# Norms between the sub-layers taken half by half, and the filter tables' loads moved ahead

## The chip, the cores and the metric

The kernel runs on one core of one Trainium2 chip. The time is device microseconds of one execution. The engines are TensorE (PE in the rows: matmuls; PEld: its weight loads), VectorE (DVE), ScalarE (ACT), GpSimd (POOL) and SyncE (SP), which issues most of the transfers. Each takes its own instructions in its own order and waits for the others by semaphores.

## The reference

A four-layer diffusion backbone in fp32 over 256 latent tokens and 256 context tokens, model width 1024. Layers 0 and 3 mix tokens by full attention, layer 1 by a Hyena long convolution, layer 2 by windowed attention. Each mixer and each MLP stands between two RMS norms:

```python
u_lat = _modulate(_rmsnorm(h_lat, g[0]), m_lat[0], m_lat[1])
o_lat, o_ctx = mixer(u_lat, u_ctx, ...)
h_lat = h_lat + m_lat[2] * _rmsnorm(o_lat, g[1])
f_lat = _conv_ffn(_modulate(_rmsnorm(h_lat, g[2]), m_lat[3], m_lat[4]), *ffn)
h_lat = h_lat + m_lat[5] * _rmsnorm(f_lat, g[3])
```

The context stream goes through the same lines with its own modulation vectors in layers 0 to 2; in layer 3 it only serves as keys and values.

## The kernel before, in words

Activations lie transposed: a tile of eight chunks of 128 channels by 512 tokens (TOK), the latent tokens in columns 0 to 255 (half v = 0), the context tokens in 256 to 511 (v = 1). A projection is cut into weight tiles of 1024 by 256. To keep fp32 accuracy each operand is split in a high part and a low part, and PE does three matmuls for every product (L574 to L576: `u_hi,w_hi`, `u_lo,w_hi`, `u_hi,w_lo`). ACT makes the high part of a weight tile (`hi`, L928), DVE the low part (`lo`, L1236).

Between two sub-layers lies what this text calls a **seam**; seam k stands ahead of sub-layer k, where sub-layer 2i is layer i's mixer and 2i+1 its MLP. A seam goes like this:

- PE sums the squares of the sub-layer's output by matmuls with a matrix of ones (`o_norm`, L611 and L603), ACT takes the root.
- DVE does `residual(k-1)`: for each half one reciprocal (L1282), then for eight chunks a scaling (L1285, `normed`) and an addition to `h` (L1290).
- ACT squares each new chunk of `h` (`norm_sums`, L933) into one of two buffers `SQ`, PE sums it (`u_norm`, L603, `hi<-squares,ones`, eight sums for each half, each of them two matmuls in the rows), ACT takes the root (L937). A square has to wait until the sum two chunks earlier has read its buffer.
- DVE does `pre_norm(k)`: for each half one reciprocal (L1325), then for each chunk a scaling (L1315). ACT turns that into `u_hi` (L972), and DVE subtracts to `u_lo` (L1320).
- PE starts the next projection with `first_tiles`: two weight tiles on the latent half (2 tiles x 8 chunks x 2 column blocks x 3 = 96 matmuls of 256 columns), chunk by chunk as `u_lo` arrives, then the same two tiles on the context half. Later tiles take all 512 columns at once.

Seams 1 to 6 have a residual of both halves; in seam 7 there is only the latent half. In seam 6 the first weight tile is wanted for the latent half alone. In seam 4 the first weight tile is half as wide (24 matmuls for each half). After the residual of an even seam DVE also finishes the next layer's modulation coefficients (`finish_mod`).

The order on each engine is the order in which the code is written. Before the change PE issues all sixteen sums of a seam ahead of the first tile, and DVE does the residual of both halves ahead of the norm of either.

The Hyena layer needs filter tables. `load_filter` issues 13 transfers from POOL's queue (L1702), whose first writes a scratch tile shared with the squares and therefore waits for the last `u_lo` of seam 2 (`u_part(2, 1, KT - 1)`). PE's `filter_stage(0)`, behind the first two tiles of that layer, waits for all 13 (`tab_in`).

Of the kernel before, what the change touches and what calls it, by code (L numbers as in the profile page):

```python
# [17 lines left out]
ALU = mybir.AluOpType  # L18
# [3 lines left out]
P = 128  # L22
# [153 lines left out]
def build(nc, a, out):  # L176

    es = ExitStack()
    with es:
# [40 lines left out]
        modv = place("modv", [P, 2, NMOD * KT])  # L220
        coef = place("coef", [P, 2, 4, KT])
        small = place("small", [P, 6, 5, 2])
# [10 lines left out]
        def region(*items):  # L233

            got, at = [], M0
            for name, shape, off in items:
# [16 lines left out]
            ("dft", [P, 2, 6 * P], None), ("h_sum", [P, 2, D], None), ("h_diff", [P, 2, D], None),  # L253
            ("decay", [P, 2, D], None), ("f_w4", [P, D], None), ("f_w", [P, 4 * FW], None), ("f_b", [P, 3], None))
        YS, VX, IF = region(("y_spec", [P, 2, 4, 512], 4 * (16 * TOK + 5 * D + 12 * P)),
                            ("x1v_tok", [P, 2, 2, 512], None), ("idft", [P, 4, SEQ], None))
# [257 lines left out]
        def _(pe):  # L514
# [75 lines left out]
            def first_tiles(n, q, sub, widths):  # L590

                V = UV[sub]
                for v in range(V):
                    ts = [t for t in range(2) if v * SEQ < widths[t]]
                    for t in ts:
                            tile(n + t, q + t, (v + 1) * SEQ, UH, UL, True, True, s0=v * SEQ,
                                 arrive=(lambda k, v=v: pe.wait_ge(*u_part(sub, v, k))) if t == ts[0] else None,
                                 done=(v + 1) * SEQ >= widths[t])
# [15 lines left out]

            def u_norm(k):

                for v in range(UV[k]):
                    for c in range(KT):
                        sum_squares(SQH[k] + KT * v + c, bank[6 + v][:, 0:SEQ], c == 0, c == KT - 1)
# [15 lines left out]
            pe.wait_ge(par_ready, 2)  # L635
            u_norm(0)
            pe.wait_ge(silu_ready, 1)
# [130 lines left out]
            def filter_stage(t):  # L768

                if t < 3:  # L770
                    if t == 0:
                        pe.wait_ge(tab_in, TAB_AT[1])
                        pe.wait_ge(mod_final, 3)
                        mm(bank[6][0:FW, 0:SEQ], FWT[0:FEMB, 0:FW], FA[0:FEMB, 0, :], start=True, stop=True).then_inc(f_mm, 1)
                    else:
                        pe.wait_ge(f_sin, t)
                        w = FW if t == 1 else 2 * FW
                        mm(bank[6][0:w, 0:SEQ], FWT[0:FW, t * FW:t * FW + w], FA[0:FW, t % 2, :], start=True,
                           stop=True).then_inc(f_mm, 1)
# [74 lines left out]
            for i in range(DEPTH):  # L854
                N = NL[i]
                if i > 0:
                    u_norm(2 * i)
                n0, q0 = FIRST["in", i], PAIR0["in", i]
# [35 lines left out]
                o_norm(2 * i)  # L894
                u_norm(2 * i + 1)

# [22 lines left out]
        def _(act):  # L919
# [22 lines left out]

            def norm_sums(k):

                for v in range(UV[k]):
                    s = slice(v * SEQ, (v + 1) * SEQ)
# [15 lines left out]
            def pre_norm(k):  # L962

                if k > 0:
                    norm_sums(k)
                shift = 3 * KT * (k % 2)
                for v in range(UV[k]):
                    s = slice(v * SEQ, (v + 1) * SEQ)
                    for c in range(KT):
# [26 lines left out]
            for c in range(KT):  # L996
                act.wait_ge(x_turned, c + 1)
                f(H[:, c, :], bank[c % 4], ACT.Copy).then_inc(h_loaded, 1)
            norm_sums(0)
            for r in range(8):  # L1000
# [219 lines left out]
        def _(dve):  # L1220
# [33 lines left out]
            def finish_mod(i, part):  # L1254
# [10 lines left out]
                for v in range(2):  # L1265
# [4 lines left out]
                    if c1 == W:  # L1270
                        tt(coef[:, v, 1, :], m[2], g[1], ALU.mult)
                        stt(coef[:, v, 2, :], m[4], 1.0, g[2], ALU.add, ALU.mult)
                        ins = tt(coef[:, v, 3, :], m[5], g[3], ALU.mult)
                ins.then_inc(mod_final, 1)
                dve.wait_ge(mod_final, i + 2 if i else part + 1)

            def residual(k, O):

                dve.wait_ge(root_ready, ROOT["o", k] + 1)
                for v in range(OV[k]):  # L1280
                    s = slice(v * SEQ, (v + 1) * SEQ)
                    link(nc.vector.reciprocal(RMS_O[:, s], RMS_O[:, s]))  # L1282

                    def scaled(c):
                        stt(TC[:, c, s], O[:, c, s], coef[:, v, 1 + 2 * (k % 2), c:c + 1], RMS_O[:, s], ALU.mult,  # L1285
                            ALU.mult).then_inc(gated, 1)
# [12 lines left out]
            def pre_norm(k):  # L1299

                shift = 3 * KT * (k % 2)
                if k > 0:
                    dve.wait_ge(h_added, R0[k - 1] + KT * OV[k - 1])
                else:
                    for v in range(2):
# [5 lines left out]
                for v in range(UV[k]):  # L1311
                    s = slice(v * SEQ, (v + 1) * SEQ)

                    def scaled(c):
# [238 lines left out]
            for i in range(DEPTH):  # L1553
# [9 lines left out]
                for t in range(4):  # L1563
                    lo(n0 + t + 2)
                    for k in mods_at(n0 + t):
                        mod(k)
                residual(2 * i, OM)
                pre_norm(2 * i + 1)
# [32 lines left out]
                for t in range(12):  # L1601
                    lo(n0 + t + 2)
                    for k in mods_at(n0 + t):
                        mod(k)
                residual(2 * i + 1, OF)
                if i + 1 < DEPTH:
# [9 lines left out]
        def _(pool):  # L1616
# [72 lines left out]
            def load_filter():  # L1689

                pool.wait_ge(*u_part(2, 1, KT - 1))
                for dst, src in ((FA[0:FEMB, 0, :], a["k_zt"]), (FWT[0:FEMB, 0:FW], a["b_f_w1"][0]),
                                 (FWT[0:FW, FW:2 * FW], a["b_f_w2"][0]), (FWT[0:FW, 2 * FW:3 * FW], a["b_f_w3"][0]),
# [83 lines left out]
```

## Time and profile before

| what | value |
|---|---|
| median of 3 runs (lowest to highest) | 2417.85 us (2417.57 to 2419.88) |
| the profiled execution's own time | 2420.38 us |
| its span in the trace | 2418.5 us |
| mean granted TensorE clock | 0.971 of full speed |
| PE busy | 2272.2 us, 94% of the span |
| DVE busy | 1594.0 us, 66% |
| ACT busy | 924.2 us, 38% |
| POOL busy | 269.1 us, 11% |

Busy time of PE counts pipelined matmuls and is no measure of how fast they go. What matters for the change are the seams: what PE waits for there, and at which clock it goes on. An idle time in brackets stands with the instruction that ended it, and names the engine and the tile that it waited for.

### The profile page before, as it was taken

Reading aid. Unit: us, or ns where it says so; the run is one execution under the profiler, and the core shown is the slowest. Engines: PE = TensorE matmul, PEld = TensorE weight load, DVE = VectorE, ACT = ScalarE, POOL = GpSimd, SP = SyncE. Lnnn points to the kernel's source line nnn. Section 1 sums busy time; section 2 is a strip of 40 time slices with the busy share of each in tenths; the row PEclk is TensorE's granted clock in tenths of the full one; section 3 lists DMA queues with packets and bytes.
Section 4 is the critical chain, followed back from the end, with each engine's and each line's share of the span. In section 5 each row is a group of like instructions: output and inputs, shape, how many; then the busy total and the mean of one; then the engine's idle time right before and its main releaser. Section 6 shows DMA issues by size and latency. Waiting matters only on the chain.

```text
span 2418.5 us, 29957 instructions
## 1 busy us (share of the span) xinstructions
PE 2272.2 (94%) x11897; PEld 1843.6 (76%) x11897; DVE 1594.0 (66%) x2844; ACT 924.2 (38%) x1373; POOL 269.1 (11%) x273
## 2 busy tenths in 40 slices
PE   6999899999988988899999989998999999898998
PEld 4867688888866755688888867476888886767997
DVE  2425887777865533787777864868777776755554
ACT  3336443332243421443332243845333223455553
POOL 0000101010010015201010001120111000101111
PEclk8999999999998999999999999999999999999999
DMA  9450434445613210334445522031444453213553
GB/s 292 158 173 3 137 122 139 134 145 165 191 55 117 91 40 0 122 106 147 136 135 176 173 88 88 1 105 62 152 135 139 146 189 123 79 32 129 180 182 114
DMA packets 289904, 296.59 MB, mean 123 GB/s; under 512 B 6418, under 2 KB 288027, under 8 KB 289638
## 3 DMA queue, kind: packets, MB, share of 16 engines
q1 hardware_dynamic: 288125, 290.11, 37.3%
q0 software_dynamic: 1232, 4.42, 0.5%
q8 instruction: 94, 1.54, 0.3%
q14 instruction: 44, 0.36, 0.0%
q10 hardware_dynamic: 409, 0.16, 0.0%
HBM read 293.61 MB, written 1.05 MB: 122 GB/s over the span
## 4 chain that ended last, share of the span: by engine, by line
PE 83%; DVE 11%; ACT 2%; DMA 2%; issue 1%; POOL 1%; SPq 0%; ACTq 0%; POOLq 0%; DVEq 0%
PE lo L574 24%; PE lo L576 23%; PE lo L575 23%; PE modp L528 2%; DVE normed L1285 2%; PE lo L827 1%; DVE h L1290 1%; PE modp L542 1%; PE hi L840 1%; DVE conv L1282 1%; PE lo L727 1%; DVE probs L1393 1%; PE lo L747 1%; DVE probs L1419 1%; DVE normed L1315 1%
## 5 line engine op out<-in xcount | busy, mean ns | idle before, releaser
L574 PE MATMUL lo<-u_hi,w_hi 128*128 128x512 f32 (+1 forms) x2328 | 835.6, 359 | 24.0 <-DVE u_lo L1320 23.0
L575 PE MATMUL lo<-u_lo,w_hi 128*128 128x512 f32 (+1 forms) x2328 | 818.1, 351 | 0.0
L576 PE MATMUL lo<-u_hi,w_lo 128*128 128x512 f32 (+1 forms) x2328 | 817.9, 351 | 0.0
L1236 DVE TENSOR_TENSOR w_lo<-w_raw,w_hi 128x2048 fp32r<-128x2048 f32 (+2 forms) x182 | 407.7, 2240 | 349.5 <-ACT w_hi L928 349.5
L928 ACT ACTIVATE w_hi<-w_raw 128x2048 fp32r<-128x2048 f32 (+2 forms) x182 | 339.7, 1867 | 518.3 <-DMA w_raw<-in_ffn_w_down 257.3
L574 PEld LDWEIGHTS lo<-u_hi,w_hi 128*128 128x128 f32 x2328 | 445.7, 191 | 94.8 <-issue 34.5
L1252 DVE SCALAR_TENSOR_TENSOR mod_acc<-mod_raw,silu_c,mod_acc 128x256 f32<-128x256 f32 x1008 | 491.2, 561 | 0.1
L576 PEld LDWEIGHTS lo<-u_hi,w_lo 128*128 128x128 f32 x2328 | 445.6, 191 | 58.6
L575 PEld LDWEIGHTS lo<-u_lo,w_hi 128*128 128x128 f32 x2328 | 446.2, 192 | 56.3 <-issue 1.2
L574 PE MATMUL lo<-mid_hi,w_hi 128*128 128x512 f32 (+1 forms) x704 | 259.2, 368 | 0.2 <-DVE conv L1587 0.2
L576 PE MATMUL lo<-mid_hi,w_lo 128*128 128x512 f32 (+1 forms) x704 | 255.8, 363 | 0.0
L575 PE MATMUL lo<-mid_lo,w_hi 128*128 128x512 f32 (+1 forms) x704 | 255.4, 363 | 0.0
L1718 POOL TENSOR_TENSOR mid_lo<-conv,mid_hi 128x512 fp32r<-128x512 f32 (+1 forms) x88 | 107.3, 1240 | 900.5 <-ACT mid_hi L1204 900.5
L576 PEld LDWEIGHTS lo<-mid_hi,w_lo 128*128 128x128 f32 x704 | 132.9, 189 | 21.6
L574 PEld LDWEIGHTS lo<-mid_hi,w_hi 128*128 128x128 f32 x704 | 133.0, 189 | 20.1 <-DVE conv L1587 0.5
L575 PEld LDWEIGHTS lo<-mid_lo,w_hi 128*128 128x128 f32 x704 | 133.1, 189 | 19.9
L603 PE MATMUL hi<-squares,ones 128*128 128x256 f32 x240 | 87.2, 495 | 40.9 <-ACT squares L933 38.9
L1204 ACT ACTIVATE mid_hi<-conv 128x512 fp32r<-128x512 f32 (+1 forms) x88 | 46.6, 576 | 201.9 <-DVE conv L1596 201.9
L603 PEld LDWEIGHTS hi<-squares,ones 128*128 128x128 f32 x240 | 44.8, 228 | 85.7 <-ACT squares L933 83.1
L1193 ACT ACTIVATE conv<-lo,par 128x512 f32<-128x512 f32 (+1 forms) x88 | 58.8, 720 | 124.1 <-PE lo L576 124.1
L1582 DVE SCALAR_TENSOR_TENSOR conv<-lo,par,conv 128x510 f32<-128x510 f32 (+1 forms) x88 | 56.3, 680 | 72.1 <-ACT conv L1193 72.1
L1596 DVE TENSOR_TENSOR conv<-conv,lo 128x512 f32<-128x512 f32 (+1 forms) x88 | 50.6, 616 | 69.4 <-PE lo L576 69.4
(232 smaller groups left out, 2158.2 us busy)
## 6 DMA issues: line engine op xcount, KB each, us to landing
w_raw<-in_ffn_w_up SPq DMA_DIRECT2D x88, 1024.0 KB, 5.1
mod_raw<-in_mod_w SPq DMA_DIRECT2D x144, 512.0 KB, 3.7
w_raw<-in_ffn_w_down SPq DMA_DIRECT2D x32, 1024.0 KB, 5.2
mod_unit<-in_mod_w SPq DMA_DIRECT2D x24, 1024.0 KB, 6.7
w_raw<-in_a_w_qkv SPq DMA_DIRECT2D x12, 1024.0 KB, 5.2
w_raw<-in_ffn_w_down SPq DMA_DIRECT2D x16, 768.0 KB, 4.4
w_raw<-in_b_w_in SPq DMA_DIRECT2D x12, 1024.0 KB, 5.1
w_raw<-in_a_w_out SPq DMA_DIRECT2D x8, 1024.0 KB, 5.2
```

Of the source, the lines that this page charges most:

```text
L528: last = mm(modp[:, at:at + 1], MA[:, k // 2 % 2, v, cc * P:(cc + 1) * P], ones[:, 0:1], start=True, stop=True)
L574: mm(o, h3[:, k, c], x, start=(first and k == 0), stop=False)
L575: mm(o, h3[:, k, c], y, start=False, stop=False)
L576: ins = mm(o, l3[:, k, c], x, start=False, stop=(last and k == nr - 1))
L603: mm(out, ones[:, :], SQ[:, s % 2, 0:out.shape[1]], start=first, stop=last).then_inc(stat_step, 1)
L928: f(WH[:, n % 3, 0:words], RAW[:, n % 3, 0:words], ACT.Copy).then_inc(hi_ready, 1)
L1193: f(CV[:, m, 0:N], bank[2 * ((q0 + 2 * s) % 2) + m][:, 0:N], ACT.Identity, scale=col("ffn_conv_w", (3 * i + 1) * FM + c), bias=col("ffn_co ...
L1236: tt(WL[:, n % 3, 0:words], RAW[:, n % 3, 0:words], WH[:, n % 3, 0:words].bitcast(F32), ALU.subtract).then_inc(lo_ready, 1)
L1252: stt(acc, MR[:, k % 2, j, :], s, acc, ALU.mult, ALU.add).then_inc(mod_step, 1)
L1582: stt(conv[m][:, :, 1:SEQ], gate[m][:, :, 0:SEQ - 1], col("ffn_conv_w", 3 * i * FM + c), conv[m][:, :, 1:SEQ], ALU.mult, ALU.add).then_inc ...
L1596: tt(CV[:, m, 0:N], CV[:, m, 0:N], bank[2 * ((q0 + 2 * s + 1) % 2) + m][:, 0:N], ALU.mult).then_inc(mf_ready, 1)
L1718: tt(ML[:, c, 0:N], CV[:, c % 2, 0:N], MH[:, c, 0:N].bitcast(F32), ALU.subtract).then_inc(ml_ready, 1)
```

## The change

The residual, the sums, the norm and the first two tiles are taken for the latent half, and then all four for the context half. On PE the sums of half v stand directly ahead of the two tiles of half v. On DVE the context half's residual stands behind the latent half's norm, inside `pre_norm`; ACT's squares are split in the same way. Since the residual of the context half now comes after `finish_mod` has written the next layer's coefficients, the MLP's gate coefficient gets a second slot (`3 + i % 2`). The filter's input table gets a place of its own (`ZT`) in place of the shared scratch tile, so `load_filter` waits only for the last tile of layer 0. Seam 7 and the start of the kernel are as before.

```diff
+        (ZT,) = region(("f_in", [P, SEQ], 4 * 16 * TOK))
...
                 V = UV[sub]
                 for v in range(V):
+                    if sub > 0:
+                        u_norm(sub, (v,))
                     ts = [t for t in range(2) if v * SEQ < widths[t]]
...
-                if i > 0:
-                    u_norm(2 * i)
...
                 o_norm(2 * i)
-                u_norm(2 * i + 1)
...
             def pre_norm(k):
 
-                if k > 0:
-                    norm_sums(k)
                 shift = 3 * KT * (k % 2)
                 for v in range(UV[k]):
+                    if k > 0:
+                        norm_sums(k, (v,))
...
-                if k > 0:
-                    dve.wait_ge(h_added, R0[k - 1] + KT * OV[k - 1])
-                else:
+                if k == 0:
...
+                    if k > 0 and v < OV[k - 1]:
+                        if v > 0:
+                            residual(k - 1, OM if k % 2 else OF, (v,))
+                        dve.wait_ge(h_added, R0[k - 1] + KT * (v + 1))
...
-                residual(2 * i, OM)
+                residual(2 * i, OM, (0,))
...
-                residual(2 * i + 1, OF)
+                residual(2 * i + 1, OF, (0,))
...
             def load_filter():
 
-                pool.wait_ge(*u_part(2, 1, KT - 1))
-                for dst, src in ((FA[0:FEMB, 0, :], a["k_zt"]), (FWT[0:FEMB, 0:FW], a["b_f_w1"][0]),
+                pool.wait_ge(tile_done, FIRST["in", 1])
+                for dst, src in ((ZT[0:FEMB, :], a["k_zt"]), (FWT[0:FEMB, 0:FW], a["b_f_w1"][0]),
...
```

PE at seam 1, before: `stat` is the output's sum, `hi` the bank of the sums of `h`, `lo` the banks of the tiles.

```order
L611 MATMUL stat<-square_sum,ones 128x512 [waits sq_added]
L603 MATMUL stat<-squares,ones 128x512 [waits sq_ready] x2
L603 MATMUL hi<-squares,ones 128x256 [waits sq_ready] x16
L574 MATMUL lo<-u_hi,w_hi 128x256 [waits u_ready,lo_ready,o_ready]
L575 MATMUL lo<-u_lo,w_hi 128x256
```

PE at seam 1, after the change: first the start of the seam, then, 96 tile matmuls later, the step from the latent to the context half.

```order
L614 MATMUL stat<-square_sum,ones 128x512 [waits sq_added]
L606 MATMUL stat<-squares,ones 128x512 [waits sq_ready] x2
L606 MATMUL hi<-squares,ones 128x256 [waits sq_ready] x8
L575 MATMUL lo<-u_hi,w_hi 128x256 [waits u_ready,lo_ready,o_ready]
L576 MATMUL lo<-u_lo,w_hi 128x256
```

```order
L576 MATMUL lo<-u_lo,w_hi 128x256
L577 MATMUL lo<-u_hi,w_lo 128x256
L606 MATMUL hi<-squares,ones 128x256 [waits sq_ready] x8
L575 MATMUL lo<-u_hi,w_hi 128x256 [waits u_ready,lo_ready,o_ready]
L576 MATMUL lo<-u_lo,w_hi 128x256
```

Eight of the sixteen sums have moved from ahead of the latent tiles to behind all 96 matmuls of them.

POOL ahead of the filter loads, before; `f_act` is the shared scratch tile.

```order
L1630 TENSOR_TENSOR square_sum<-square_sum,squares 128x512 [waits sq_added,sq_ready] x4
L1702 DMA f_act<-in_k_zt 33x256 [waits u_ready,tile_done]
L1702 DMA f_w<-in_b_f_w 33x64
L1702 DMA f_w<-in_b_f_w 64x64 x3
L1702 DMA f_b<-in_b_f_b 64x1 x4
```

POOL at the same place after the change:

```order
L1632 TENSOR_TENSOR square_sum<-square_sum,squares 128x512 [waits sq_added,sq_ready] x4
L1704 DMA f_in<-in_k_zt 33x256 [waits tile_done]
L1704 DMA f_w<-in_b_f_w 33x64
L1704 DMA f_w<-in_b_f_w 64x64 x3
L1704 DMA f_b<-in_b_f_b 64x1 x4
```

`f_in` is the new place. The loads keep their order; the first has lost its wait for `u_ready`.

## Rows read from the trace of the kernel before

**Rows 1.** The page: busy times (share of the span), and the chain by engine.

```profile
PE 2272.2 (94%) x11897; PEld 1843.6 (76%) x11897; DVE 1594.0 (66%) x2844; ACT 924.2 (38%) x1373; POOL 269.1 (11%) x273
PE 83%; DVE 11%; ACT 2%; DMA 2%; issue 1%; POOL 1%; SPq 0%; ACTq 0%; POOLq 0%; DVEq 0%
```

**Rows 2.** Timeline, seam 1, PE: start, duration, instruction [idle before, releaser].

```profile
275.33 1.97 PE L603 MATMUL stat<-squares,ones 128*128 128x512 f32 x4
281.56 7.01 PE L603 MATMUL hi<-squares,ones 128*128 128x256 f32 x16 [4.26 <-ACT squares L933]
289.44 5.38 PE L603 MATMUL hi<-squares,ones 128*128 128x256 f32 x16 [0.87 <-ACT squares L933]
297.06 0.40 PE L574 MATMUL lo<-u_hi,w_hi 128*128 128x256 f32 x1 [2.24 <-DVE u_lo L1320]
...
313.03 0.95 PE L528 MATMUL modp<-ones,mod_acc 128*128 128x1 f32 x8
...
322.56 0.40 PE L574 MATMUL lo<-u_hi,w_hi 128*128 128x512 f32 x1
```

**Rows 3.** Timeline, seam 1, DVE and ACT.

```profile
285.69 1.75 DVE L1282 RECIPROCAL conv<-conv 128x256 f32<-128x256 f32 x1
288.61 0.47 ACT L937 ACTIVATE conv<-hi,eps 128x256 f32<-128x256 f32 x1 [0.79 <-PE hi L603]
293.45 1.75 DVE L1325 RECIPROCAL conv<-conv 128x256 f32<-128x256 f32 x1
295.24 1.28 DVE L1315 SCALAR_TENSOR_TENSOR normed<-h,coef,conv 128x256 f32<-128x256 f32 x3
...
301.58 1.75 DVE L1325 RECIPROCAL conv<-conv 128x256 f32<-128x256 f32 x1
303.37 1.28 DVE L1315 SCALAR_TENSOR_TENSOR normed<-h,coef,conv 128x256 f32<-128x256 f32 x3
...
310.99 2.29 DVE L1236 TENSOR_TENSOR w_lo<-w_raw,w_hi 128x2048 fp32r<-128x2048 f32 x1 [1.20 <-ACT w_hi L928]
```

**Rows 4.** Timeline, PE, seam 7, which has the latent half alone.

```profile
2198.82 6.06 PE L603 MATMUL hi<-squares,ones 128*128 128x256 f32 x16 [4.42 <-ACT squares L933]
...
2209.10 0.55 PE L574 MATMUL lo<-u_hi,w_hi 128*128 128x256 f32 x1 [4.22 <-DVE u_lo L1320]
```

**Rows 5.** Timeline, PE, seams 2 (first two rows) and 3: latent sums, first tile.

```profile
686.99 6.91 PE L603 MATMUL hi<-squares,ones 128*128 128x256 f32 x16 [4.26 <-ACT squares L933]
...
703.47 0.55 PE L574 MATMUL lo<-u_hi,w_hi 128*128 128x256 f32 x1 [3.22 <-DVE u_lo L1320]
...
1013.33 6.27 PE L603 MATMUL hi<-squares,ones 128*128 128x256 f32 x16 [4.26 <-ACT squares L933]
...
1028.83 0.36 PE L574 MATMUL lo<-u_hi,w_hi 128*128 128x256 f32 x1 [2.24 <-DVE u_lo L1320]
```

**Rows 6.** Timeline, kernel's start: eight sums with all of `h` ready.

```profile
26.81 4.93 PE L603 MATMUL hi<-squares,ones 128*128 128x256 f32 x16 [1.39 <-ACT squares L933]
...
28.87 0.85 ACT L933 ACTIVATE squares<-h 128x256 f32<-128x256 f32 x2 [0.42 <-PE hi L603]
...
31.77 0.47 ACT L937 ACTIVATE conv<-hi,eps 128x256 f32<-128x256 f32 x1 [0.79 <-PE hi L603]
```

**Rows 7.** Busy time by stretch: us, five engines (x), granted clock, DMA share, GB/s.

```profile
297.00:300.00 3.00, 2.94 (x14) 2.97 (x15) 3.00 (x9) 1.87 (x5) 0.00 (x0) 0.54 0.00 0
1029.00:1032.00 3.00, 3.00 (x25) 2.94 (x24) 3.00 (x9) 2.04 (x4) 0.00 (x0) 1.00 0.00 0
2209.00:2212.00 3.00, 2.90 (x13) 2.93 (x14) 3.00 (x8) 1.87 (x5) 0.00 (x0) 0.50 0.00 0
```

**Rows 8.** Timeline, POOL and PE: filter loads and the first filter stages.

```profile
716.85 0.72 POOL L1702 DMA_DIRECT2D f_act<-in_k_zt  x1 [66.03 <-DVE u_lo L1320]
...
735.94 1.11 PE L774 MATMUL hi<-f_act,f_w 33*64 33x256 f32 x2 [7.71 <-DMA dft<-in_k_dft]
739.93 1.11 PE L778 MATMUL hi<-f_act,f_w 64*64 64x256 f32 x2 [2.88 <-ACT f_act L1138]
```

More of the change, by code:

```diff
@@ L220, in build @@
         modv = place("modv", [P, 2, NMOD * KT])
-        coef = place("coef", [P, 2, 4, KT])
+        coef = place("coef", [P, 2, 5, KT])
         small = place("small", [P, 6, 5, 2])
@@ L613, in o_norm, with u_norm @@
                     sum_squares(SQO[k] + c, out, False, c == KT - 1)
-            def u_norm(k):
-                for v in range(UV[k]):
+            def u_norm(k, vs):
+                for v in vs:
                     for c in range(KT):
@@ L635, in _ @@
             pe.wait_ge(par_ready, 2)
-            u_norm(0)
+            u_norm(0, (0, 1))
             pe.wait_ge(silu_ready, 1)
@@ L773, in filter_stage @@
                         pe.wait_ge(mod_final, 3)
-                        mm(bank[6][0:FW, 0:SEQ], FWT[0:FEMB, 0:FW], FA[0:FEMB, 0, :], start=True, stop=True).then_inc(f_mm, 1)
+                        mm(bank[6][0:FW, 0:SEQ], FWT[0:FEMB, 0:FW], ZT[0:FEMB, :], start=True, stop=True).then_inc(f_mm, 1)
                     else:
@@ L941, in o_root, with norm_sums @@
                 root(SUMMED["o", k], bank[4][:, 0:N], RMS_O[:, 0:N])
-            def norm_sums(k):
-                for v in range(UV[k]):
+            def norm_sums(k, vs):
+                for v in vs:
                     s = slice(v * SEQ, (v + 1) * SEQ)
@@ L998, in _ @@
                 f(H[:, c, :], bank[c % 4], ACT.Copy).then_inc(h_loaded, 1)
-            norm_sums(0)
+            norm_sums(0, (0, 1))
             for r in range(8):
@@ L1272, in finish_mod, with residual @@
                         stt(coef[:, v, 2, :], m[4], 1.0, g[2], ALU.add, ALU.mult)
-                        ins = tt(coef[:, v, 3, :], m[5], g[3], ALU.mult)
+                        ins = tt(coef[:, v, 3 + i % 2, :], m[5], g[3], ALU.mult)
                 ins.then_inc(mod_final, 1)
                 dve.wait_ge(mod_final, i + 2 if i else part + 1)
-            def residual(k, O):
+            def residual(k, O, vs):
                 dve.wait_ge(root_ready, ROOT["o", k] + 1)
-                for v in range(OV[k]):
+                for v in vs:
                     s = slice(v * SEQ, (v + 1) * SEQ)
@@ L1284, in scaled @@
                     def scaled(c):
-                        stt(TC[:, c, s], O[:, c, s], coef[:, v, 1 + 2 * (k % 2), c:c + 1], RMS_O[:, s], ALU.mult,
+                        stt(TC[:, c, s], O[:, c, s], coef[:, v, 3 + k // 2 % 2 if k % 2 else 1, c:c + 1], RMS_O[:, s], ALU.mult,
                             ALU.mult).then_inc(gated, 1)
```

## Prediction

> **What bounds the kernel now.** The page comes first: PE is busy for 94% of the span and holds 83% of the chain that ended last, DVE 11% [rows 1]. So PE sets the time, except where it waits, and the seams are such places. There the timeline is to be read: seam 1 for PE [rows 2], and beside it for DVE and ACT [rows 3]. Eight lines of PE show the order: the output's sum ends at 277.30, PE idles 4.26 us, the latent sums end at 288.57, the context sums at 294.82, and the first tile starts at 297.06. In these 19.8 us PE does little; DVE does the residual of both halves and the reciprocal and first scalings of the norm. In front of the first tile the sums are not what is late: the latent root (288.61, 0.47 us) is there at 289.08, but DVE takes its reciprocal at 293.45, after the context half's residual. That is the wait which the change attacks. From 297.06 PE runs through both tiles, latent then context, without a pause until 322.56, because DVE finishes the context norm well ahead.
>
> **What the change gains at the start of a seam.** DVE no longer does the context residual before the latent norm, so the first tile waits for the latent sums alone. Seam 7 already has that form: the last sum ends at 2204.88, the first tile starts at 2209.10, 4.22 us later (root, reciprocal, scaling, `u_hi`, `u_lo`) [rows 4]. Put behind the latent sums of the other seams, that gives the new start. Seam 1: 288.57 + 4.22 = 292.79 against 297.06, a gain of 4.3. Seam 2: 693.90 + 4.22 = 698.12 against 703.47, 5.35; seams 4 and 6 repeat that pattern (DVE has `finish_mod` to do there, which will fall into the wait for the root). Seam 3: 1019.60 + 4.22 against 1028.83, 5.0; seam 5 repeats it [rows 2, 4, 5]. Together 4.3 + 3 x 5.35 + 2 x 5.0 = **30.4 us gained**. Seam 7 does not change.
>
> **What it adds in the middle of a seam.** PE takes its matmuls in the order written, and after the change the eight context sums stand behind the 96 latent tile matmuls, as the order of instructions in the section on the change shows. What are they worth there? In seam 1 the 120 matmuls from 297.06 to 313.03 took 15.97 us and the next 72, from 313.98 to 322.56, 8.6 us, so 0.12 us each at full clock; 96 are 15.97 - 24 x 0.12 = 13.1 us [rows 2]. In this time DVE is through: it needs 6.3 us for the latent norm (295.24 to 301.58) and 7.8 us for the context residual (285.69 to 293.45) [rows 3], 14.1 us counted from its first scaling, which lies 1.8 us ahead of the first tile. So at 12.3 us the whole context half of `h` is ready, but ACT has squared only two chunks of it, since there are two buffers and PE reads neither until it is done with the tiles at 13.1. From then on square and sum take turns. The kernel's start shows that case: eight sums with `h` ready take 4.93 us, with ACT waiting for PE, and PE for ACT [rows 6]. Behind the last sum comes the same chain of 4.22 us as in seam 7. So PE does no tile for 4.93 + 4.22 = **9.15 us between the halves**, six times: 54.9 us. Before, there was nothing in this place.
>
> **The clock.** Behind a pause PE restarts slowly. After 4.2 us without a matmul in seam 7 the granted clock was 0.50 in 2209 to 2212, which is the level of 1.2 GHz; after 2.24 us it was 0.54 in seam 1 and 1.00, 2.4 GHz, in seam 3 [rows 7]. Seam 1 gives the price: 120 matmuls took 15.97 us in place of 120 x 0.12 = 14.4, so about 1.5 us for a restart. The new pause has 4.2 us without a matmul at its end, like seam 7's, so I charge 1.5 for the context tiles of seams 1, 2, 3, 5 and 6, 7.5 us. In seams 3 and 5 the latent tiles lose their warm start too, as their pause grows from 2.24 to 4.22: 1.2 each (1.5 less some 0.3 that DVE's pace cost there), 2.4 us. The Trainium skill ("TensorE: Matmul & The Clock Gate", section "HAM oscillation — how this bites in real kernels") speaks against the change at this place: it says that a loop which idles again and again between bursts pays the cold restart for each burst. Seam 7's 0.50 agrees; by this rule the sum would be the same, without it some 10 us less.
>
> **Smaller terms.** Seam 4: the first tile's 24 context matmuls would take 2.9 us, but now they follow DVE, which gives a chunk every 0.79 us (6.34 us for eight) [rows 3], so 7 x 0.79 + 0.36 = 5.9: 3.0 us more, in place of a restart. Seam 6: only one tile has a context half there, 48 x 0.12 + 1.5 = 7.2 us, and the next tile's low weights come 8.1 us after the first context tile matmul (in seam 1 DVE's L1236 ends at 313.28, 9.9 us after the first context scaling, which lies 1.8 us ahead of the tile) [rows 3]: 0.9 us. In the other seams two tiles cover that. I cost the second coefficient slot at nothing: the instructions are the same.
>
> **The filter tables.** POOL sat 66 us until the last `u_lo` of seam 2, then issued 13 loads, and PE waited 7.71 us for the last of them, `dft`, ahead of `filter_stage(0)` [rows 8]. After the change the loads start with the seam, some 36 us earlier (seam 2's output sums begin some 6.2 us ahead of its latent sums at 686.99, as in seam 1) [rows 2, 5, 8], and the weight tile that SP loads beside them is not needed before both first tiles are done. The load's wait leaves PE's path wholly: **7.7 us gained**. What is late next is DVE and ACT's chain between the first two filter stages, 2.88 us, which was there before and stays. Bounds: 6 (if DVE is still at work on the first tile when PE arrives) to 9.2 (if the tile after it also starts at full clock).
>
> **The sum.** -30.4 + 54.9 + 7.5 + 2.4 + 3.0 + 0.9 = +38.3 for the six seams, -7.7 for the tables: **+30.6 us**. The profiled execution took 2420.38 (span 2418.5), 2.5 above the median of the runs, so 2420.38 + 30.6 = 2451 in the terms of the trace, and 2417.85 + 30.6 = **2448** as a median. Behind a seam PE is the bound in layers 0 to 2, so I carry delays through at full size. Bounds of the unknowns: no restart costs and no pacing at seams 4 and 6 would take off up to 13.8 (2435). If the clock falls during the context sums too, eight of them take up to 7.0 us, as in seam 1's latent sums at [rows 2], in place of 4.93: 6 x 2.1 = 12.6 more (2461).
>
> **Rivals.** First, *faster*: the context sums cost PE no pause because squares and sums go on beside the latent tiles, and the context tiles follow at once. Then only the gains remain: 30.4 + 7.7, 2380 us. The point from which this decides is a pause of (30.4 + 7.7) / 6 = 6.3 us per seam, restart included: below it the change wins. For it speaks that DVE has the context residual done before the latent tiles end; against it that eight sums through two buffers need PE itself, in a queue where the tiles stand first. The Trainium skill (the same page, section "Step-by-step: what each phase is for") says that PE pulls only weight loads ahead and keeps matmuls in program order, which excludes this rival; the rows, where the sums come as written, do not speak against that.
>
> Second, *no change*: the sums are mostly overlapped and only the chain behind them is left: 6 x (4.22 + 1.5) = 34.3, less 38.1, 2414 us. It needs the same overtaking in part.
>
> Third, *slower by more*: the pauses shift ACT and DVE so that low weights or bank releases come late behind each context tile. In seam 1 the second tile ends some 12.9 us after the context tiles' start and the next low weights come at 8.1, so 4.8 us are left; if that is used up by 3 us more in each seam, 2466 us.
>
> Fourth, the tables' move doesn't do what it says: something else (DVE's chain, POOL's issue beside DVE) holds `filter_stage(0)` as long. Then 2456 us, inside the range.
>
> **How the numbers follow.** The forecast (the pause of about 9 us in each of six seams) gets 0.83 with the fourth rival in it; slower by more 0.08; faster 0.06; no change 0.03. The range is 2435 to 2461, the bounds above; about 0.8 of the chance is in it. A difference under 0.2% (4.8 us) can hardly be told from no change here. Faster by more than that: 0.06. Within it: 0.03. Slower: 0.91.
>
> **What would show it.** In the profile of the changed kernel: (1) the first tile of seams 1 to 6 starts about 4.2 us after the latent sums' end; (2) a row of eight sums (x16) stands behind the 96 latent matmuls, about 4.9 us long, and the next tile matmul waits 4.2 us for `u_lo`; (3) a granted clock near 0.5 behind that wait; (4) `filter_stage(0)` with no wait for a DMA. I am wrong if the pause between the halves is under 6.3 us, or if PE's first tile still waits for the context residual.

## Result and profile after

| | before | after |
|---|---|---|
| median (lowest to highest) | 2418.86 us (2417.57 to 2421.93, 4 runs) | 2453.16 us (2450.12 to 2456.97, 4 runs) |
| profiled execution, its span | 2420.38, 2418.5 | 2452.41, 2450.5 |
| mean granted TensorE clock | 0.971 | 0.961 |

The ratio is 1.0141, with a 95% interval of 1.0123 to 1.0159. The change makes the kernel 34.3 us slower; the prediction was 2448 us, 30.2 us more than the 2417.85 that it started from.

Three lines of the page of the changed kernel: busy times, the chain by engine, and the group of tile matmuls that carry the wait for a chunk (busy us, mean ns | idle before, of that to the releaser).

```profile
PE 2283.0 (93%) x11897; PEld 1862.4 (76%) x11897; DVE 1595.0 (65%) x2844; ACT 924.5 (38%) x1373; POOL 266.7 (11%) x273
...
PE 87%; DVE 7%; ACT 3%; issue 1%; DMA 0%; POOL 0%; SPq 0%; ACTq 0%; DVEq 0%; POOLq 0%
...
L575 PE MATMUL lo<-u_hi,w_hi 128*128 128x512 f32 (+1 forms) x2328 | 845.5, 363 | 58.1 <-DVE u_lo L1322 57.4
```

The same instructions run as in [rows 1], to the count. DVE's share of the chain is down from 11% to 7%, which is what the change was after, but PE has taken it over. The group of the third line had 23.0 us of waits for `u_lo` on the page of the kernel before; now there are 57.4:

```profile
L574 PE MATMUL lo<-u_hi,w_hi 128*128 128x512 f32 (+1 forms) x2328 | 835.6, 359 | 24.0 <-DVE u_lo L1320 23.0
```

Seam 1 of the changed kernel, timeline of PE (start, duration, instruction, idle before and releaser).

```profile
273.68 1.97 PE L606 MATMUL stat<-squares,ones 128*128 128x512 f32 x4
279.91 7.06 PE L606 MATMUL hi<-squares,ones 128*128 128x256 f32 x16 [4.26 <-ACT squares L933]
291.20 0.55 PE L575 MATMUL lo<-u_hi,w_hi 128*128 128x256 f32 x1 [4.22 <-DVE u_lo L1322]
...
304.76 4.82 PE L606 MATMUL hi<-squares,ones 128*128 128x256 f32 x16
313.79 0.55 PE L575 MATMUL lo<-u_hi,w_hi 128*128 128x256 f32 x1 [4.22 <-DVE u_lo L1322]
...
319.05 1.21 PE L529 MATMUL modp<-ones,mod_acc 128*128 128x1 f32 x8
320.12 0.37 PE L575 MATMUL lo<-u_hi,w_hi 128*128 128x256 f32 x1
...
328.83 0.40 PE L575 MATMUL lo<-u_hi,w_hi 128*128 128x512 f32 x1
```

Read it against [rows 2]. The first tile now starts 15.55 us after the end of the output's sum (275.65 to 291.20), before 19.76 (277.30 to 297.06): the gain at the start is there. But the context sums, which took 5.38 us ahead of the first tile, now stand at 304.76 behind the latent tiles, and the context tiles wait for the chain behind them. From the last latent matmul to the first context matmul PE does no tile for 9.03 us. The whole seam, up to the first 512-column matmul, takes 53.18 us instead of 45.26 (277.30 to 322.56): 7.9 us more.

ACT in the same pause (the same columns) shows why the sums could not be done earlier.

```profile
298.75 0.42 ACT L933 ACTIVATE squares<-h 128x256 f32<-128x256 f32 x1 [3.59 <-DVE h L1290]
299.48 0.42 ACT L933 ACTIVATE squares<-h 128x256 f32<-128x256 f32 x1 [0.32 <-DVE h L1290]
305.45 0.85 ACT L933 ACTIVATE squares<-h 128x256 f32<-128x256 f32 x2 [5.55 <-PE hi L606]
306.71 0.85 ACT L933 ACTIVATE squares<-h 128x256 f32<-128x256 f32 x2 [0.42 <-PE hi L606]
307.98 0.85 ACT L933 ACTIVATE squares<-h 128x256 f32<-128x256 f32 x2 [0.42 <-PE hi L606]
309.61 0.47 ACT L937 ACTIVATE conv<-hi,eps 128x256 f32<-128x256 f32 x1 [0.79 <-PE hi L606]
```

Two chunks are squared at 300; the third waits 5.55 us for PE to read the first, and PE is in the tiles until 304.76. After that square and sum take turns, as at the kernel's start [rows 6].

The clock around that place (stretch; us; five engines busy (x); granted clock; DMA share, GB/s):

```profile
309.00:313.50 4.50, 0.57 (x3) 0.17 (x2) 3.28 (x5) 1.48 (x4) 0.00 (x0) 0.92 0.00 0
313.50:316.00 2.50, 2.21 (x10) 2.24 (x11) 2.50 (x8) 1.65 (x4) 0.00 (x0) 0.50 0.00 0
316.00:318.00 2.00, 2.00 (x12) 2.00 (x11) 2.00 (x7) 1.43 (x4) 0.00 (x0) 0.50 0.00 0
318.00:320.00 2.00, 2.00 (x13) 2.00 (x13) 0.81 (x3) 1.56 (x1) 0.00 (x0) 0.60 0.00 0
320.00:325.00 5.00, 5.00 (x44) 5.00 (x44) 2.80 (x3) 1.71 (x3) 0.00 (x0) 1.00 0.12 29
```

Behind the pause the clock is 0.50, the level of 1.2 GHz, until past 318, and 24 context matmuls run 0.21 us apart instead of 0.12. Seams 2 to 6 show 0.50 too over the first 4.4 to 5.2 us behind the same pause.

The filter stages in seam 2, PE and POOL (timeline), against [rows 8]:

```profile
686.97 0.72 POOL L1704 DMA_DIRECT2D f_in<-in_k_zt  x1 [29.98 <-PE lo L577]
...
693.55 0.80 POOL L1704 DMA_DIRECT2D dft<-in_k_dft  x1
...
741.05 0.64 PE L777 MATMUL hi<-f_in,f_w 33*64 33x256 f32 x2
744.57 0.64 PE L781 MATMUL hi<-f_act,f_w 64*64 64x256 f32 x2 [2.88 <-ACT f_act L1138]
```

POOL issues the first load 0.8 us after the start of the seam (686.16 here), where it came 37.0 us after it before (679.89 and 716.85). The first stage waits for nothing, each of the two stages takes 0.64 us in place of 1.11, and the 2.88 us between them stay.

### The profile page after: what moved, and what is told of

It is laid out like the page before. It is cut to its first block, busy times and chain, and to the rows that moved or that the text cites. A ratio compares the mean times of both kernels' runs of the same rounds, so it can differ in the third digit from the quotient of the medians.

```text
span 2450.5 us, 29963 instructions
## 1 busy us (share of the span) xinstructions
PE 2283.0 (93%) x11897; PEld 1862.4 (76%) x11897; DVE 1595.0 (65%) x2844; ACT 924.5 (38%) x1373; POOL 266.7 (11%) x273
## 4 chain that ended last, share of the span: by engine, by line
PE 87%; DVE 7%; ACT 3%; issue 1%; DMA 0%; POOL 0%; SPq 0%; ACTq 0%; DVEq 0%; POOLq 0%
PE lo L575 24%; PE lo L577 24%; PE lo L576 24%; PE hi L606 3%; PE modp L529 2%; PE lo L830 1%; PE hi L843 1%; PE modp L543 1%; DVE conv L1327 1%; PE lo L730 1%; DVE probs L1395 1%; PE lo L750 1%; DVE probs L1421 1%; DVE normed L1317 1%; ACT squares L933 1%
## 5 line engine op out<-in xcount | busy, mean ns | idle before, releaser
L575 PE MATMUL lo<-u_hi,w_hi 128*128 128x512 f32 (+1 forms) x2328 | 845.5, 363 | 58.1 <-DVE u_lo L1322 57.4
L576 PE MATMUL lo<-u_lo,w_hi 128*128 128x512 f32 (+1 forms) x2328 | 827.1, 355 | 0.0
L577 PE MATMUL lo<-u_hi,w_lo 128*128 128x512 f32 (+1 forms) x2328 | 826.7, 355 | 0.0
L575 PEld LDWEIGHTS lo<-u_hi,w_hi 128*128 128x128 f32 x2328 | 454.9, 195 | 130.7 <-issue 70.7
L577 PEld LDWEIGHTS lo<-u_hi,w_lo 128*128 128x128 f32 x2328 | 454.9, 195 | 58.5
L576 PEld LDWEIGHTS lo<-u_lo,w_hi 128*128 128x128 f32 x2328 | 455.8, 196 | 56.3 <-issue 1.2
L606 PE MATMUL hi<-squares,ones 128*128 128x256 f32 x240 | 81.8, 484 | 35.9 <-ACT squares L933 32.5
```

Of the source, the lines that this page charges most:

```text
L575: mm(o, h3[:, k, c], x, start=(first and k == 0), stop=False)
L576: mm(o, h3[:, k, c], y, start=False, stop=False)
L577: ins = mm(o, l3[:, k, c], x, start=False, stop=(last and k == nr - 1))
L606: mm(out, ones[:, :], SQ[:, s % 2, 0:out.shape[1]], start=first, stop=last).then_inc(stat_step, 1)
```

## Where the time went, stretch by stretch

This table is worked out from PE's timelines of the profiled executions. A seam counts from the start of the output's square-sum matmul (2.84 us ahead of the end of the output's sums) to the first 512-column tile matmul; seam 2 contains the first filter stages. Seam 6 has no such matmul, so it counts with layer 3's mixer up to seam 7. The MLPs of layers 0 to 2, between the seams, take 357.33 or 357.34 us in every kernel and are left out.

| us | before | after | tables alone | halves alone | sums inside | filled wait, again | tables, filled | early residual | early, filled |
|---|---|---|---|---|---|---|---|---|---|
| start to seam 1 | 274.5 | 272.8 | 268.5 | 269.7 | 269.9 | 270.2 | 272.5 | 272.6 | 272.3 |
| seam 1 | 48.1 | 56.0 | 48.1 | 56.0 | 50.3 | 53.7 | 46.9 | 48.7 | 47.0 |
| seam 2 | 61.1 | 59.0 | 52.8 | 69.0 | 52.7 | 55.8 | 51.1 | 52.9 | 50.8 |
| layer 1's mixer | 265.2 | 265.5 | 266.2 | 266.0 | 264.8 | 265.0 | 265.5 | 265.5 | 265.5 |
| seam 3 | 47.0 | 55.5 | 47.9 | 55.2 | 49.1 | 52.4 | 47.0 | 48.2 | 47.0 |
| seam 4 | 43.1 | 49.4 | 44.1 | 49.4 | 47.9 | 49.8 | 43.1 | 46.0 | 45.6 |
| layer 2's mixer | 180.9 | 179.7 | 179.7 | 179.7 | 181.1 | 182.1 | 181.3 | 179.7 | 182.0 |
| seam 5 | 47.0 | 55.4 | 47.0 | 55.4 | 49.1 | 52.4 | 47.0 | 48.5 | 47.0 |
| seam 6 and mixer | 152.6 | 158.9 | 152.5 | 158.9 | 156.3 | 160.8 | 152.5 | 158.1 | 156.0 |
| seam 7 and MLP | 210.4 | 209.6 | 211.3 | 210.2 | 210.9 | 212.8 | 213.5 | 211.7 | 210.4 |

After against before: +7.9 in seam 1, -2.1 in seam 2, +8.6, +6.3, +8.4 and +6.3 in seams 3 to 6. The step from the end of the first two tiles to the next tile, with two filter stages in it, went from 12.75 us (728.22 to 740.97) to 4.0 (741.12 to 745.14), -8.7; so seam 2 itself is +6.6. The six seams add 44.1 us, the tables take 8.7 off, the mixers, the start and the end another 3.4: 32.0, the difference of the spans. What stands in one row of the table is not passed on or taken back in another. The start moves by up to 6 us from one execution to the next in a part that no edit touches, so the table's other rows tell more than the total of a single execution.

## Experiments

The expectations call the kernels e1 to e7, in the order of this section. The second measurement of e4 and those of e5 to e7 were taken on another chip than the first four; the kernel before took 2418.42 us on the one and 2419.10 us on the other.

**Each part alone.** The first kernel (e1) is the kernel before with the tables' move only:

```diff
+        (ZT,) = region(("f_in", [P, SEQ], 4 * 16 * TOK))
...
-                pool.wait_ge(*u_part(2, 1, KT - 1))
+                pool.wait_ge(tile_done, FIRST["in", 1])
...
```

> The kernel before with the filter tables' move alone (own place for the filter input, loads released by the last tile of layer 0); norms and sums in the old order. Theory: PE's wait for the transfer ahead of the first filter stage (7.7 us before, 8.7 us with the slower restart behind it, read from the two traces) vanishes and nothing else moves: 8 to 9 us faster than before, 2410 us. Rival: the wait is only replaced by another one ahead of the same stage (VectorE, POOL's issue), so that the gain seen in the changed kernel belongs to the halves: within 3 us of before.

Measured: 2411.98 us (2408.72 to 2415.88), 0.9971 of before (0.9960 to 0.9983), 6.4 us less. In the table seam 2 is 8.3 us shorter, the other seams are within 1 us. On PE's timeline what is left is the wait of 2.88 us ahead of the second filter stage, as in the changed kernel:

```profile
722.17 0.64 PE L775 MATMUL hi<-f_in,f_w 33*64 33x256 f32 x2
725.69 1.11 PE L779 MATMUL hi<-f_act,f_w 64*64 64x256 f32 x2 [2.88 <-ACT f_act L1139]
```

The second kernel (e2) is the changed one with the tables' move undone:

```diff
-        (ZT,) = region(("f_in", [P, SEQ], 4 * 16 * TOK))
...
-                pool.wait_ge(tile_done, FIRST["in", 1])
+                pool.wait_ge(*u_part(2, 1, KT - 1))
...
```

> The changed kernel with the tables' move undone: norms half by half, the filter loads wait for the last low part again. Theory: the halves alone cost 43 us by the seams of the two traces, less some 3 us that other stretches differ by; the time is 2418.9 + 34.3 + 8.7 = 2462 us. Rival: the tables' wait hides in the pauses of the second seam anyway, so that undoing the move costs nothing: 2453 us as the changed kernel.

Measured: 2462.61 us (2459.77 to 2466.09), 1.0179 (1.0164 to 1.0195), 44.2 us more than before. One line of PE's timeline shows what the tables meet there:

```profile
747.02 1.11 PE L776 MATMUL hi<-f_act,f_w 33*64 33x256 f32 x2 [9.07 <-DMA dft<-in_k_dft]
```

The wait is 9.07 us where it was 7.71 [rows 8]. With it, seam 2 is 8.0 us longer than before and the other five as in the changed kernel. So the change is a loss of some 44 us in the halves and a gain of 6.4 us (without the halves) to 9.5 (with them, 2462.61 to 2453.16) in the tables, since the wait that the tables' move takes away is longer with the halves. The tables' move does what it says, and the rival that it does nothing falls.

**Sums taken out of the pause.** The theory says that the pause comes from the place of the eight context sums in PE's order. The rival was that DVE's longer way (norm, residual, norm) makes it. So the sums alone are moved (e3): one or two of them behind single chunks of the second latent tile, everything else as in the changed kernel.

```diff
+            PLACE = {(1, 0): (0,), (1, 1): (1, 2), (1, 2): (3,), (1, 3): (4, 5), (1, 4): (6, 7)}
...
-                    if sub > 0:
-                        u_norm(sub, (v,))
+                    if sub > 0 and v == 0:
+                        u_norm(sub, (0,))
+                    def inside(k, t):
+                        for c in PLACE.get((t, k), ()):
+                            sum_squares(SQH[sub] + KT + c, bank[7][:, 0:SEQ], c == 0, c == KT - 1)
...
```

> The changed kernel with the context half's eight sums moved on PE from behind the two latent tiles to between the chunks of the second latent tile (one or two sums behind each of its first five chunks); VectorE and ScalarE as in the changed kernel. Theory: the pause between the halves is the sums (4.8 us) and the chain behind them (4.2 us); with the sums inside the tile, PE is about 17 us with latent tiles and sums in place of 13.7 + 4.8, and most of the chain runs beside the last three chunks, so 2 us of pause are left and the clock stays up: 4 to 6 us a seam, 2420 to 2430 us. Rival: the context half's residual on VectorE is what ends the pause, and the sums only wait for it wherever they stand: within 6 us of the changed kernel, 2447 to 2459 us.

Measured: 2422.97 us (2420.49 to 2427.76), 1.0020 (1.0010 to 1.0029). PE's timeline in seam 1, at the first sum and at the first context matmul:

```profile
296.88 0.59 PE L614 MATMUL hi<-squares,ones 128*128 128x256 f32 x2
297.12 0.47 PE L575 MATMUL lo<-u_hi,w_hi 128*128 128x256 f32 x1
297.43 0.28 PE L576 MATMUL lo<-u_lo,w_hi 128*128 128x256 f32 x1
...
307.57 0.36 PE L575 MATMUL lo<-u_hi,w_hi 128*128 128x256 f32 x1 [2.08 <-DVE u_lo L1330]
```

The pause shrinks from 9.03 to 2.08 us, and 30.2 of the 34.3 us come back. DVE's work is the same, so the place of the sums is the cause; that is shown, not only argued. A sum now costs PE 0.24 us (296.88 to 297.12) and 0.19 more for the tile matmul behind it (0.31 to the next in place of 0.12), 0.43, or 3.4 us for eight. Those are new: before, the sums lay in time in which PE had nothing else to do. Six times 3.4 and six waits of 2.08 are 33 us, more than the 30.4 that the earlier start was reckoned at. So the halves still lose: this kernel, which has the tables' gain, is 11.0 us above the one with the tables' move alone. The sum of 33 against 30.4 accounts for only some 2.5 us of that. In the table seams 4 and 6 alone are each 3.8 us longer than with the tables alone; there PE also waits 2.02 us ahead of the first inner sum for its square (seam 4) and 0.71 us for the next tile's low weights (seam 6). The rest is not taken apart.

**The clock behind the pause (e4).** 28 matmuls of 256 columns, whose result nobody reads, are put behind the context sums of the changed kernel, where PE waits. If the restart at 1.2 GHz costs time, it should come back.

```diff
+                    if sub > 0:
+                        pe.wait_ge(lo_ready, n + 2)
+                        pe.wait_ge(root_ready, ROOT["o", sub - 1] + 1)
+                        for _ in range(28 if v else 0):
+                            mm(bank[4][:, 0:SEQ], WH[:, (n + 1) % 3, 0:P], WH[:, (n + 1) % 3, 0:SEQ], start=True, stop=True)
```

> The changed kernel with 28 idle matmuls of 256 columns (their results go to a free bank and are not read) behind the context sums of each seam, in PE's 4.2 us wait for the first context chunk; they end before the chunk is there. Theory: the first 24 context matmuls run at the level of 1.2 GHz since PE has done nothing for 4.2 us; with the wait filled they run at 2.4 GHz and each seam with both tiles gets some 2.2 us back: 10 to 13 us faster than the changed kernel, 2440 to 2443 us. Rival: the slow first matmuls are paced by VectorE's chunks, not by the clock: no change, 2453 us.

Measured: 2451.02 us (2450.76 to 2451.25), 1.0131 (1.0116 to 1.0146), only 2.1 us under the changed kernel's median. Yet the clock did what it should: the stretches of the changed kernel shown above, in this one:

```profile
309.00:313.50 4.50, 4.24 (x27) 3.48 (x27) 1.33 (x1) 1.83 (x5) 0.00 (x0) 1.00 0.00 0
313.50:316.00 2.50, 1.62 (x14) 1.45 (x14) 2.46 (x7) 1.31 (x3) 0.00 (x0) 1.00 0.00 0
316.00:318.00 2.00, 2.00 (x18) 1.98 (x17) 2.00 (x7) 1.37 (x3) 0.00 (x0) 1.00 0.00 0
318.00:320.00 2.00, 2.00 (x19) 1.97 (x18) 2.00 (x7) 1.44 (x4) 0.00 (x0) 1.00 0.00 0
```

1.00 all the way, 2.4 GHz, and seams 1, 2, 3 and 5 are 2.2, 3.3, 3.1 and 3.0 us shorter than in the changed kernel; seam 4, where DVE paces the context tile, is 0.5 longer. So the rival that DVE paces these matmuls falls outside seam 4, though the total came out near its 2453 us. Of these gains the 2.2 of seam 1 belongs to the context tiles; in seams 2, 3 and 5 the latent tiles too ran at a higher clock here, 0.59 over their first 4.2 us against 0.50 in the changed kernel. To see where the rest went the same kernel ran again beside others. The table has this second execution.

> The filled wait of e4 once more, unchanged, to tell what its missing gain is. In e4 the seams gained 11 us by the trace (as expected), but the start, layer 2's mixer and layer 3 took 10 us more, and the whole moved by 2. Theory: those stretches differ from run to run by transfers and have nothing to do with the filling: in this trace they are back to the changed kernel's (start 273, layer 2's mixer 179.7, layer 3's MLP 209.6), and the time is 2442 to 2445 us. Rival: the filling itself makes them longer: 2451 us and the same stretches again.

Measured: 2444.75 us (2443.09 to 2449.36), 1.0108 (1.0092 to 1.0123). The two times of one kernel differ by 6.3 us; 4.4 of that is the start ahead of seam 1 (274.6 and 270.2 us in the two profiled executions), and whether the other chip has a part in it is not shown. The time lies in the range that was expected, but not for the reason given: the start alone came down, and the other stretches did not go back. In both executions layer 2's mixer, seam 6 with its mixer, and seam 7 with layer 3's MLP are longer than in the changed kernel: 2.4, 1.9 and 3.2 us in the second. The clock goes with the first. The windows cover about the same 20 us of layer 2's attention, 99 us behind the start of seam 4, first in the changed kernel, then with the filled wait:

```profile
1523.00:1528.00 5.00, 3.94 (x26) 2.15 (x24) 4.20 (x20) 4.97 (x15) 0.82 (x4) 1.00 0.01 3
1528.00:1533.00 5.00, 3.85 (x24) 2.00 (x24) 4.40 (x17) 4.49 (x10) 0.38 (x2) 1.00 0.00 0
1533.00:1538.00 5.00, 3.46 (x25) 2.01 (x24) 4.86 (x14) 3.38 (x8) 2.73 (x3) 1.00 0.00 0
1538.00:1543.00 5.00, 4.56 (x28) 2.35 (x28) 4.69 (x19) 4.77 (x15) 0.60 (x3) 1.00 0.00 0
```

```profile
1511.00:1516.00 5.00, 4.45 (x24) 3.06 (x22) 3.14 (x13) 3.26 (x8) 0.58 (x3) 0.66 0.00 0
1516.00:1521.00 5.00, 3.53 (x20) 1.86 (x20) 4.65 (x20) 4.49 (x14) 0.60 (x3) 1.00 0.02 3
1521.00:1526.00 5.00, 4.84 (x36) 2.50 (x32) 4.54 (x10) 5.00 (x10) 2.33 (x2) 1.00 0.00 0
1526.00:1531.00 5.00, 3.34 (x13) 1.35 (x13) 3.75 (x18) 3.21 (x11) 0.58 (x3) 0.78 0.00 0
```

PE is busy for 3.3 to 4.8 us of each 5 in both kernels, yet the clock is 0.66 and 0.78 in two of the stretches with the filled wait, where the edit touches nothing. The kernel before the change has a milder drop at the same place (0.94 and 0.89 over 10 us each, 180.9 us in the table). All ten traces fit: read in stretches of 10 us, the lowest clock behind the first 50 us of seam 4 is 0.83 to 0.89 in the six whose mixer takes 180.9 us or more, and 1.00 in the four that take 179.7. Two of the six, the kernel before and the one with the sums inside, have no unused matmuls, so the filling is not needed for the drop. Why it comes in one kernel and not in the other, the rows do not say. In seam 6 with its mixer the filled wait has a wait of 1.95 us for the next tile's low weights, and its clock is 0.83 over 10 us from 110 us behind the start of the seam; the changed kernel has no such wait, and 1.00 there. How much of the 1.9 us each of these is stays open. In layer 3's MLP the clock is 1.00 in both, but PE waits where the changed kernel has no such wait: of the answer to what PE waits for between 2214 and 2430, with the filled wait (us in total, times, longest):

```profile
PE lo L575 <- DVE conv L1594: 0.8, 2, 0.6
PE lo L575 <- DVE w_lo L1241: 0.7, 1, 0.7
PE lo L575 <- DVE conv L1603: 0.4, 1, 0.4
```

That is 1.9 of its 3.2 us; what makes DVE late there stays open. The filling is no sure cause: with the tables alone, without it, this stretch has a wait of 1.1 us for `conv`, and the last kernel below, with it, takes 210.4 us as the kernel before.

**The same filling on the version with the tables alone (e5).** 22 or 14 such matmuls (even and odd seams) behind the sixteen sums of the first kernel, where PE waits for the root and the norm.

```diff
...
+            FILL = (22, 14)
...
+                if sub > 0:
+                    pe.wait_ge(lo_ready, n + 1)
+                    pe.wait_ge(root_ready, ROOT["o", sub - 1] + 1)
+                    for _ in range(FILL[sub % 2]):
+                        mm(bank[4][:, 0:SEQ], WH[:, n % 3, 0:P], WH[:, n % 3, 0:SEQ], start=True, stop=True)
...
```

> The kernel before with the tables' move, and with idle matmuls of 256 columns (22 in even seams, 14 in odd ones) behind the sixteen sums of each seam, in PE's wait of 3.2 or 2.2 us for the first latent chunk; norms in the old order. Theory: what the slow restart costs in seams 1, 2 and 6 of the kernel before, some 1.5 us each, comes back, 4 to 5 us below the tables alone: 2407 us. Rival: the first matmuls are paced by VectorE there, and the filling gives nothing: 2412 us as with the tables alone.

Measured: 2411.51 us (2409.78 to 2412.77), 0.9967 (0.9955 to 0.9979), no different from the 2411.98 without filling. Seams 1 to 4 are 1.2, 1.7, 0.9 and 1.0 us shorter, and layer 2's mixer 1.6 and layer 3's MLP 2.1 longer. The gain of 4.8 us in the seams is there between these two executions, and most of it is lost behind them. It can't all be put down to the filling: in seam 3 the clock over the first 3 us of the tiles was 0.53 with the tables alone but 1.00 in the kernel before, which has no filling either, and seams 3 and 4 took 47.0 and 43.1 us there, as with it. And seam 6, where 1.5 us was expected, did not move (152.5 both times), though the clock at its first tile rose from 0.52 to 1.00. So the total is the rival's; seam 6 fits its reason, that DVE paces these matmuls, while seams 1 and 2 fit the theory.

**Better cover for the halves (e6, e7).** Two more kernels ask whether the halves can win at all if the pause goes. The first (e6) takes the kernel with the sums inside and lets VectorE do the context half's reciprocal, and in odd seams two chunks of its residual, while it waits for the latent root; the sums then move some chunks ahead.

```diff
+            EARLY = (2, 0)
...
+                        if v == 0 and OV[k - 1] == 2:
+                            residual(k - 1, OM if k % 2 else OF, (1,), 0)
...
```

> The kernel with the sums inside the latent tiles (e3), and on VectorE a part of the context half's residual (its reciprocal, and two chunks in odd seams) moved into VectorE's 3.5 us wait for the latent root; the sums stand earlier accordingly. Theory: the 2.1 us that PE still waited between the halves falls under 1 us, 1.3 to 1.8 us a seam: 2412 to 2416 us, about the tables alone and below before. Rival: the chain behind the last sum sets the pause whatever VectorE did earlier: 2423 us as e3.

Measured: 2422.42 us (2418.36 to 2426.30), 1.0014 (1.0003 to 1.0024): no gain over 2422.97. The wait for the context norm in seam 1 is down from 2.08 to 0.63 us, seams 1, 3, 4 and 5 are 1.5, 0.9, 1.8 and 0.7 shorter and layer 2's mixer 1.4, but seam 6 with its mixer is 1.9 longer, seam 7 with its MLP 0.8, and the start 2.6. So the pause falls as the theory says (0.63 us in odd seams, 1.35 in even ones), but the total does not; in seam 6 PE now waits 1.96 us for the next tile's low weights, against 0.71 us with the sums inside (e3). The second kernel (e7) adds 28 unused matmuls between the latent sums and the first latent tile.

```diff
+                        pe.wait_ge(lo_ready, n + 2)
+                        pe.wait_ge(root_ready, ROOT["o", sub - 1] + 1)
+                        for _ in range(28):
+                            mm(bank[4][:, 0:SEQ], WH[:, (n + 1) % 3, 0:P], WH[:, (n + 1) % 3, 0:SEQ], start=True, stop=True)
...
```

> e6 with 28 idle matmuls in PE's 4.2 us wait between the latent sums and the first latent chunk of each seam. Theory: all seven seams start their tiles at 2.4 GHz, some 1.3 us each where VectorE does not pace them: 6 to 9 us below e6, 2404 to 2409 us. Rival: as the filled wait of e4, which moved the whole time by 2 us only: 2412 to 2416 us.

Measured: 2413.27 us (2411.11 to 2418.58), 0.9976 (0.9967 to 0.9986). The clock over the first latent matmuls of seam 1, without and with the filling:

```profile
290.50:293.50 3.00, 2.63 (x12) 2.66 (x13) 3.00 (x9) 1.90 (x4) 0.00 (x0) 0.50 0.00 0
293.50:296.50 3.00, 3.00 (x20) 3.00 (x19) 3.00 (x8) 1.63 (x4) 0.00 (x0) 0.68 0.01 3
```

```profile
290.00:293.00 3.00, 2.41 (x19) 2.40 (x20) 3.00 (x9) 2.12 (x5) 0.00 (x0) 1.00 0.00 0
293.00:296.00 3.00, 3.00 (x26) 2.95 (x26) 3.00 (x9) 1.64 (x4) 0.00 (x0) 1.00 0.03 8
```

Here 9.2 us of the median come back: 1.7, 2.1, 1.2 and 1.4 in seams 1, 2, 3 and 5, 2.1 and 1.3 in seams 6 and 7 with what follows, 0.4 in seam 4, less 2.4 lost in layer 2's mixer. That is slightly more than the 6 to 9 us that were expected; the 2404 to 2409 us were missed because e6, from which they were reckoned, had missed its own range. With everything done for them, the halves arrive where the tables' move alone already is: three versions beat both kernels, at 2411.5, 2412.0 and 2413.3 us, and their differences are smaller than their spread. The simplest of the three is the kernel before with the filter loads moved.

## Why the prediction held, and where it was off

**The forecast's mechanism is the one that decided.** The prediction said a pause of 9.15 us between the halves, 4.93 for the sums and 4.22 for the chain. Measured in seam 1: 4.82 from the start of the sums to their end, 4.22 behind them, 9.03 together; in seam 2, 717.81 to 726.85, 9.04. Taking the sums out of that place gave 30.2 us back.

**The gain at the start came as worked out.** The first tile starts 4.22 to 4.25 us after the latent sums, and 4.2 us earlier in seam 1 than before, where 4.3 was forecast; over the six seams the gain is 30.2 against 30.4. ([rows 2] shows six lines of PE, not eight; the times read from them are right.)

**The clock's restart was the mis-sized term.** I charged 1.5 us for a restart of the context tiles, from 120 matmuls of seam 1 that took 15.97 us. In the changed kernel the first 24 context matmuls all run at the lower level, 5.26 us (313.79 to 319.05) in place of 24 x 0.12 = 2.9: a restart of 2.4 us. In the stretch that the 1.5 was taken from, only 17 matmuls had run at that level (297.06 to 300.67). The latent tiles lose more too: their wait is 4.22 where it was 2.24, and the 96 take 13.56 us in seam 1 in place of 13.1. Step by step, measured against forecast: seam 1 +7.9 and +6.4, seam 2 +6.6 and +5.3, seams 3 and 5 +8.6 and +8.4 against 6.85 each. The forecast of 38.3 for the six seams was 44.1. The filled wait confirms this size: with the clock at 1.00 behind the pause, seam 1 becomes 2.2 us shorter. The Trainium skill ("TensorE: Matmul & The Clock Gate", section "What's actually happening") says that the throttled state is the default and that activity releases it; the row of 1.00 behind the unused matmuls agrees.

**Seams 4 and 6**, with the terms for DVE's pace and for the late low weights, came at +6.3 each, forecast 6.8 and 6.2. In seam 6 two errors cancel: in the changed kernel PE has no wait for low weights there, for which 0.9 was charged, and the restart took more than its 1.5.

**The tables** gave 8.7 us in seam 2, forecast 7.7 (bounds 6 to 9.2): the wait of 7.71 went whole, and without it both filter stages run in 0.64 us in place of 1.11, another 0.9. With the tables' move alone the first stage does and the second does not (8.3).

**What made the total better than these terms** is the start (-1.7), layer 2's mixer (-1.2) and the end (-0.8), stretches that vary from one execution to the next by as much. So the nearness of the total, 30.6 forecast and 32.0 between the spans, is partly luck: the seams were 5.8 us dearer than forecast, and the tables (1.0) and these stretches (3.4) took 4.4 of it back. The bound at the top of the range, a falling clock during the sums, did not come: eight sums took 4.82 in place of 7.0, and the clock was 1.00 up to 309.

**The rivals.** *Faster* and *no change* needed the sums to get past the latent tiles; the order and the 5.55 us that ACT waits for PE show that they do not. *Slower by more* needed late weights behind the context tiles: in seam 1 no such wait is there, and PE goes on from 320.12 to 328.83 without a pause. *The tables do nothing* fell with the first kernel. All four signs named for the step were met: 4.2 us to the first tile, eight sums of about 4.9 us and a wait of 4.2, a clock of 0.50 behind it, and a first filter stage without a wait.

## What to carry to other kernels

When a chain of small reductions is split so that one half starts earlier, look where the other half's reductions land on the engine that works in order: behind a long run of matmuls they become a pause of their own length plus the whole chain behind them. Look at the new waits too: in the changed kernel the tiles began at the lower clock behind every one of the twelve waits of 4.2 us in seams 1 to 6. Reductions that lay in idle time of the busy engine were free; moved between its matmuls they cost 0.43 us each here, so even a perfect placement had to win more than 3.4 us in each seam to pay. Cost the parts of a change apart: here a small move of loads was worth 6 us, and it was hidden inside a change that lost 34.

## What the runs showed of the hardware

- A wait of the same length does not cost the same at each place. Behind 4.22 us, 20 latent matmuls of 256 columns ran at the lower level in seam 1 (291.20 to 295.6), 24 context matmuls at the next wait of 4.22 (313.79 to 319.05); behind 2.08 us, with the sums inside, none did in seam 1 (0.12 us apart from 307.76).
- The same wait at the same place need not cost the same in two kernels either. Behind 2.24 us ahead of seam 3 the clock was 1.00 in the kernel before [rows 7] and 0.53 over the same length with the tables alone, whose seam 3 was 0.9 us longer.
- Matmuls whose result nobody reads kept the granted clock at 1.00 through the waits of seam 1, but part of what they gained in the seams was lost elsewhere: layer 2's mixer took 181.3 to 182.1 us in the kernels with such matmuls, 179.7 in four of those without, 180.9 and 181.1 in the other two. In all six traces of over 180 us the clock fell for a while, 90 to 130 us behind the start of seam 4, to 0.66 and 0.78 over 5 us with the filled wait; what sets the drop off is not shown.
